# A fifth weight buffer for the experts, laid over idle tables, and four fixed experts instead of two at the head of the order

**Trace summary.** The page is one execution under the profiler, slowest core; times in us unless marked ns, Lnnn a source line. Parts: engine busy times, 40 slices in busy tenths (PEclk is TensorE's granted clock), DMA queues, the critical chain, the costliest instruction groups (busy, mean ns, idle before and its releaser), DMA issues.

```text
span 1511.8 us, 22444 instructions
## 1 busy us (share of the span) xinstructions
PE 1391.0 (92%) x9065; PEld 685.0 (45%) x9065; DVE 587.7 (39%) x1300; ACT 331.2 (22%) x626; POOL 106.2 (7%) x158
## 2 busy tenths in 40 slices
PE   4799898999999999899899988899999999998994
PEld 1345557444444444344444445473444444453441
DVE  1125635333334343333446155353343333333333
ACT  1101423112222122121310334221222212121122
POOL 3400000000000000000221053100000000000002
PEclk9899989999999999999999999999999999999998
DMA  9997744799999999999985445748999999999992
GB/s 327 363 337 246 272 186 169 297 420 419 414 419 419 419 416 417 395 419 418 394 273 198 136 170 179 280 165 360 415 418 416 418 419 419 417 402 421 418 416 112
DMA packets 106249, 514.54 MB, mean 340 GB/s; under 512 B 9578, under 2 KB 10773, under 8 KB 56097
## 3 DMA queue, kind: packets, MB, share of 16 engines
q1 hardware_dynamic: 100112, 498.03, 82.9%
q0 software_dynamic: 6032, 15.06, 3.0%
HBM read 507.68 MB, written 2.24 MB: 337 GB/s over the span
## 4 chain that ended last, share of the span: by engine, by line
PE 73%; DMA 15%; DVE 5%; ACT 3%; SPq 2%; issue 1%; POOL 0%; DVEq 0%; ACTq 0%
PE bank L1143 26%; PE bank L755 11%; DMA big<-in_w_up_dram 11%; PE bank L1166 9%; PE bank L1131 7%; PE bank L1175 6%; PE bank L743 4%; DMA big<-in_w_in_attn_dram 2%; PE bank L1084 1%; DMA big<-in_w_ada_dram 1%; PE bank L770 1%; PE bank L1093 1%; PE bank L723 1%; DMA big<-in_w_down_dram 1%; ACT big L1377 1%
## 5 line engine op out<-in xcount | busy, mean ns | idle before, releaser
L1143 PE MATMUL bank<-big 128*32 128x512 f32 (+2 forms) x2304 | 406.4, 614 | 34.1 <-DMA big<-in_w_up_dram 32.3
L1143 PEld LDWEIGHTS bank<-big 128*32 128x32 f32 (+2 forms) x2304 | 134.6, 128 | 299.7 <-issue 299.7
L1166 PE MATMUL bank<-big 128*32 128x512 f32 (+1 forms) x1152 | 204.4, 597 | 1.3 <-DMA big<-in_w_down_dram 1.3
L755 PE MATMUL bank<-big,hT 128*128 128x512 f32 (+1 forms) x416 | 177.8, 588 | 7.8 <-DMA big<-in_w_in_attn_dram 7.8
L1131 PEld LDWEIGHTS bank<-onehot,big 128*128 128x128 bf16 x2688 | 151.2, 98 | 43.6 <-issue 43.3
L1131 PE MATMUL bank<-onehot,big 128*128 128x128 bf16 x2688 | 168.4, 219 | 0.0
L1448 ACT ACTIVATE big<-bank,sl 128x512 bf16<-128x512 f32 x108 | 74.2, 687 | 360.5 <-PE bank L1166 360.5
L1175 PE MATMUL bank<-big,back 128*128 128x512 bf16 x648 | 149.0, 379 | 0.0
L1892 DVE TENSOR_TENSOR big<-big,bank 128x256 f32<-128x256 f32 x56 | 23.6, 422 | 298.6 <-ACT big L1440 298.6
L1918 DVE SCALAR_TENSOR_TENSOR xn<-bank,sl,big 128x512 f32<-128x512 f32 x108 | 81.1, 751 | 128.8 <-ACT big L1448 128.8
L755 PEld LDWEIGHTS bank<-big,hT 128*128 128x128 f32 x416 | 80.1, 194 | 103.9 <-issue 94.1
(11 more groups left out here) (314 smaller groups left out, 1070.9 us busy)
## 6 DMA issues: line engine op xcount, KB each, us to landing
big<-in_w_gate_dram SPq DMA_DIRECT2D x128, 1024.0 KB, 10.0
big<-in_w_up_dram SPq DMA_DIRECT2D x128, 1024.0 KB, 12.1
big<-in_w_down_dram SPq DMA_DIRECT2D x128, 1024.0 KB, 14.2
big<-in_w_ada_dram SPq DMA_DIRECT2D x23, 2048.0 KB, 12.0
big<-in_w_in_rec_dram SPq DMA_DIRECT2D x8, 2048.0 KB, 11.8
big<-in_w_in_attn_dram SPq DMA_DIRECT2D x4, 2048.0 KB, 16.7
big<-in_w_out_attn_dram SPq DMA_DIRECT2D x2, 2048.0 KB, 11.3
big<-in_w_out_rec_dram SPq DMA_DIRECT2D x2, 2048.0 KB, 11.7
```

Source lines behind the costliest of these rows:

```text
L755: mm = pe.matmul(bk[:, 0:w.shape[2]], hT[:, c, g * P:(g + 1) * P], w[:, c, :], start=(c == 0), stop=(c == KC - 1))
L1143: mm = pe.matmul(gub[r, :], hg[:, b, c, r], gu_slot[RING[l][(n0 + q) % U]][:, :, c, :], start=(c == 0), stop=(c == KC - 1))
L1166: mm = pe.matmul(yb[half][r, :], hsT[:, f, r], d_slot[(n0 + q) % U][:, f, half * 512:(half + 1) * 512], start=(f == 0), stop=(f == 1))
```

**Starting point.**

| what | value |
|---|---|
| median of 3 runs | 1513.34 us |
| the profiled execution | 1513.58 us, span 1511.8 us |
| TensorE (PE) busy | 1391.0 us, 92% of the span |
| VectorE (DVE), ScalarE (ACT) busy | 587.7 us (39%), 331.2 us (22%) |
| moved by DMA | 514.54 MB, mean 340 GB/s |
| chain that ended last | PE 73%, DMA 15%, DVE 5% |
| TensorE idle until a gate or up load came | 32.3 us, 16 times |

**Computes.**

```python
def moe(x, w_router, router_bias, w_gate, w_up, w_down, ws_gate, ws_up, ws_down):
    scores = jax.nn.sigmoid((xt @ w_router).astype(jnp.float32))
    _, idx = lax.top_k(scores + router_bias.astype(jnp.float32), TOP_K)      # 8 of 64
    gate = gate / jnp.sum(gate, axis=-1, keepdims=True) * ROUTE_SCALE
    ...
    def expert_block(args):
        xb, e = args
        hb = jax.nn.silu(xb @ w_gate[e]) * (xb @ w_up[e])                    # 1024 x 256 each
        return hb @ w_down[e]                                                # 256 x 1024
    ...
    shared = (jax.nn.silu(xt @ ws_gate) * (xt @ ws_up)) @ ws_down
    return (routed + shared.astype(jnp.float32)).astype(x.dtype).reshape(shp)
```

**Change tried.** The rings get five buffers. The fifth gate-and-up buffer is a hole of 4096 columns in the tile of constants `cst`, over tables that are idle in the expert phase; those that the second layer's mixer needs again (`dft`, `expo`) are loaded a second time between the layers. The fifth down buffer is the tile `hT`, which holds the layer's input for the router and the shared expert; it is free once the shared expert's gate and up products are done. Four experts are fixed instead of two, and fill steps 0 and 1, which are both T steps now. SyncE's loads at the head of a layer are reordered. The two additions that lifted the fixed experts in the ranking become a table. In the overflow branch `hT` is rebuilt first.

```diff
-U = 4
-SEQUENCE = "TMMTTTTTMTTTTMTTTTMDMMTTMTDQ"
+U = 5
+SEQUENCE = "TTMMTTTTMTTTTMTTTTMDMMTTMTDQ"
-STATIC, DOUBLE = 2, SEQUENCE.count("D")
+STATIC, DOUBLE = 4, SEQUENCE.count("D")
...
-        gu_slot = [big[:, k * 4096:(k + 1) * 4096].rearrange(...) for k in range(U)]
-        d_slot = [big[:, 16384 + k * 2048:16384 + (k + 1) * 2048].rearrange(...) for k in range(U)]
+        gu_slot = [big[:, k * 4096:(k + 1) * 4096].rearrange(...) for k in range(U - 1)]
+        gu_slot += [cst[:, first_of:first_of + HOLE].rearrange(...)]
+        d_slot = [big[:, 16384 + k * 2048:16384 + (k + 1) * 2048].rearrange(...) for k in range(U - 1)]
+        d_slot += [hT[:, :, :].rearrange("p (c k) t -> p c (k t)", c=2)]
...
-        RING = [[FREE[l], 3, SLOT[T["out", l, 0]], SLOT[T["out", l, 1]]] for l in range(2)]
+        RING = [[FREE[l], 3, 4, SLOT[T["out", l, 0]], SLOT[T["out", l, 1]]] for l in range(2)]
...
                 load_down(1, of("w_down", l, 0), d_in[l][1])
+                load_gate_up(ring[2], of("w_gate", l, 1), of("w_up", l, 1), gu_in[l][2])
                 sp.wait_ge(mm_done, tile_job[T["out", l, 0]] + 1)
-                load_gate_up(ring[2], of("w_gate", l, 1), of("w_up", l, 1), gu_in[l][2])
+                load_gate_up(ring[3], of("w_gate", l, 2), of("w_up", l, 2), gu_in[l][3])
+                sp.wait_ge(mm_done, tile_job[T["out", l, 1]] + 1)
+                load_gate_up(ring[4], of("w_gate", l, 3), of("w_up", l, 3), gu_in[l][4])
                 sp.wait_ge(xa_ready, 3 * (l + 1))
                 load_down(2, of("w_down", l, 1), d_in[l][2])
-                sp.wait_ge(mm_done, tile_job[T["out", l, 1]] + 1)
+                load_down(3, of("w_down", l, 2), d_in[l][3])
                 sp.wait_ge(id_ready, l + 1)
-                ids = {}
+                ids = {n: n - 1 for n in range(1, STATIC + 1)}
...
                 def next_down(n):
-                    if n == U:
+                    if n == U - 1:
+                        sp.wait_ge(sh_gu, l + 1)
+                    elif n == U:
                         sp.wait_ge(sh_y, l + 1)
                     elif n > U:
                         sp.wait_ge(y_filled, 2 * (l * NS + OWNER[n - U] + 1))
...
                     for q in range(m):
                         if n0 + q not in ids:
                             next_gate_up(n0 + q, c0 + q)
-                        if n0 + q < U:
-                            next_down(n0 + q)
                     if s + 1 < NS:
                         next_gate_up(STEPS[s + 1][3], STEPS[s + 1][1])
                     for q in range(m):
-                        if n0 + q >= U:
+                        if n0 + q >= U - 1:
                             next_down(n0 + q)
...
                     load_tiles(T["in", 1, 0], T["in", 1, 3], early=range(T["in", 1, 0]))
+                    sp.dma_start(cst[:, mid_cst:end_of], A["cst"][:, mid_cst:end_of]).then_inc(again_in, 16)
...
             def hyena_forward():
+                pe.wait_ge(again_in, 16)
...
-                link(dve.scalar_tensor_tensor(out=key, in0=bk[:, 2 * NE:3 * NE], scalar=float(NE),
-                                              in1=cs("slot", 0, NE), op0=ALU.mult, op1=ALU.subtract))
-                dve.tensor_scalar(key[:, 0:1], key[:, 0:1], 1024.0 * NE, None, ALU.add)
-                dve.tensor_scalar(key[:, 1:2], key[:, 1:2], 512.0 * NE, None, ALU.add).then_inc(key_ready, 1)
+                dve.scalar_tensor_tensor(out=key, in0=bk[:, 2 * NE:3 * NE], scalar=float(NE),
+                                         in1=cs("order"), op0=ALU.mult, op1=ALU.subtract).then_inc(key_ready, 1)
```

More of the change, by code:

```diff
@@ L53, in plan @@
         m = len(WIDTHS[kind])
-        steps += [(kind, column[kind] if i else 0, m, n)]
-        column[kind] += m if i else 0
+        first = i < STATIC // 2
+        steps += [(kind, 2 * i if first else column[kind], m, n)]
+        column[kind] += 0 if first else m
         n += m
@@ L75 @@
 NS = len(STEPS)
+HOLE = 4096
 OWNER = [None] + [s for s, (_, _, m, _) in enumerate(STEPS) for _ in range(m)]
@@ L131, in constants @@
     out["slot"] = np.broadcast_to(np.arange(1, 2 * P + 1), (P, 2 * P))
+    lead = np.array([512 << (STATIC - 1 - i) for i in range(STATIC)])
+    order = np.arange(1, NE + 1)
+    order[0:STATIC] -= lead * NE
+    out["order"] = np.broadcast_to(order, (P, NE))
     out["spread"] = np.repeat((t % ROWS)[:, None] == np.arange(G)[None, :], P, axis=1)
-    caps = np.array([1024 + 64, 512 + 64] + [128] * DOUBLE + [64] * (NE - SMALL - STATIC - DOUBLE) + [32] * SMALL)
+    caps = np.array(list(lead + 64) + [128] * DOUBLE + [64] * (NE - SMALL - STATIC - DOUBLE) + [32] * SMALL)
     out["caps"] = np.broadcast_to(caps, (P, NE))
     out["tok"] = np.stack([t + 1, t + P + 1], axis=1)
-    use = ["ident", "pair", "fold", "spread", "zemb", "window", "rope", "namask", "flip", "dft"]
+    use = ["ident", "pair", "fold", "spread", "zemb", "window", "rope", "namask", "flip", "dft", "expo"]
     out = {k: out[k] for k in use + [k for k in out if k not in use]}
@@ L141, in constants @@
         at += a.shape[1]
+        if k == "expo":
+            at += HOLE - (at - place["spread"][0])
     masks = [((t[:, None] // m) ^ 1) == (t[None, :] // m) for m in LEVELS] + [np.eye(P) > 0]
@@ L225, in trunk_kernel @@
         lmask = sb("lmask", [P, 8 * P], U8)
-        lrem = sb("lrem", [P, D])
         x = sb("x", [P, G, D])
@@ L263, in trunk_kernel @@
         ident = cs("ident")
-        lrest = lrem[:, :]
+        first_of, end_of = place["spread"][0], place["expo"][1]
+        lrest = cst[:, end_of:end_of + D]
         expo = cs("expo").bitcast(BF16)
@@ L309, in trunk_kernel @@
         QK = hT[:, :, :].rearrange("p (b a h) t -> p b a (h t)", b=2, a=2)
-        gu_slot = [big[:, k * 4096:(k + 1) * 4096].rearrange("p (a c f) -> p a c f", a=2, c=KC) for k in range(U)]
-        d_slot = [big[:, 16384 + k * 2048:16384 + (k + 1) * 2048].rearrange("p (c n) -> p c n", c=2) for k in range(U)]
+        gu_slot = [big[:, k * 4096:(k + 1) * 4096].rearrange("p (a c f) -> p a c f", a=2, c=KC) for k in range(U - 1)]
+        gu_slot += [cst[:, first_of:first_of + HOLE].rearrange("p (a c f) -> p a c f", a=2, c=KC)]
+        d_slot = [big[:, 16384 + k * 2048:16384 + (k + 1) * 2048].rearrange("p (c n) -> p c n", c=2) for k in range(U - 1)]
+        d_slot += [hT[:, :, :].rearrange("p (c k) t -> p c (k t)", c=2)]
         xb = wk[:, 4096:7168].bitcast(BF16).rearrange("p (g a c t) -> p g a c t", g=G, a=3, c=KC)
@@ L344, in trunk_kernel @@
         ev_done = sem("ev_done")
-        cst0_in, cst_in, cst2_in = sem("cst0_in"), sem("cst_in"), sem("cst2_in")
+        cst0_in, cst_in, cst2_in, again_in = sem("cst0_in"), sem("cst_in"), sem("cst2_in"), sem("again_in")
         ada3_in = sem("ada3_in")
@@ L385, in trunk_kernel @@
         flag_ready, sh_step = sem("flag_ready"), sem("sh_step")
-        OV = [{k: sem(f"over{l}_{k}") for k in ("in", "gu", "sg", "step", "h", "y", "add")} for l in range(2)]
+        OV = [{k: sem(f"over{l}_{k}") for k in ("in", "gu", "sg", "step", "h", "y", "add", "turn", "hT")} for l in range(2)]
         farg_ready = sem("farg_ready")
@@ L503, in load_tiles @@
                     if n == 9:
-                        sp.dma_start(cst[:, mid_cst:], A["cst"][:, mid_cst:]).then_inc(cst2_in, 16)
+                        sp.dma_start(cst[:, mid_cst:end_of], A["cst"][:, mid_cst:end_of]).then_inc(cst2_in, 16)
+                        sp.dma_start(cst[:, first_of + HOLE:], A["cst"][:, end_of:]).then_inc(cst2_in, 16)
             def load_gate_up(k, wg, wu, s):
@@ L819, in filter_job @@
                     pe.wait_ge(hf_ready, 4)
-                    pe.wait_ge(cst2_in, 16)
+                    pe.wait_ge(cst2_in, 32)
                     m, of = ((0, 0), (2, 1), (3, 0))[i]
@@ L1212, in experts @@
                 with pe.If(pe.value_load(flagi[0:1, 0:1], min_val=0, max_val=1) > 0):
+                    pe.wait_ge(ov["step"], 1)
+                    for k in range(4):
+                        for c in (2 * k, 2 * k + 1):
+                            for g in range(G):
+                                at = c % 2 * 256 + g * P
+                                for a in range(3):
+                                    mm = pe.matmul((gub, tb, yb[0], yb[1])[k][:, at:at + P], xb[:, g, a, c, :], onehot[:, 0, 0, :],
+                                                   start=(a == 0), stop=(a == 2))
+                        mm.then_inc(ov["turn"], 1)
+                    pe.wait_ge(ov["hT"], 4)
                     with pe.Fori(0, NE) as e:
@@ L1978, in then @@
                         dve.wait_ge(ov["step"], n)
+                    then(dve.tensor_copy(onehot[:, 0, 0, :], ident))
+                    for k, bk in enumerate((GUB[l], TB[l], YB[l][0], YB[l][1])):
+                        dve.wait_ge(ov["turn"], k + 1)
+                        dve.tensor_copy(hT[:, 2 * k:2 * k + 2, :], bk[:, :].rearrange("p (c t) -> p c t", c=2)).then_inc(ov["hT"], 1)
```

**Outcome.** Run time stayed within half a per cent, down by 0.49%.

The kernel takes 1505.34 us (median of 5 runs, 1504.46 to 1506.56) against 1512.98 us for the kernel before (5 runs, 1512.21 to 1513.72): ratio 0.9951, 95% interval 0.9936 to 0.9965, so 7.6 us or 0.5% faster. The profiled execution took 1505.29 us with a span of 1503.5 us, 8.3 us less than before.

A forecast was written before the change was run, and what follows sets the result against it. The prediction took the weight stream to bound the expert phases. It summed 2 x 2.5 us for one more load per layer and 3.5 us for later gaps, about 8.5 us: 1505 us, 8 in 10 between 1499 and 1511.

The forecast's parts named there:

- What bounds the expert phases: Expert phases: the weight stream binds, DMA full at 419 GB/s past a layer's first steps; TensorE needs 16.1 us per two-expert step.
- Where the extra load comes from: Head of each layer: the two extra fixed experts net one more load, 1.05 MB, 2.5 us per layer, not six.
- The full stream from the end of step 1: Each layer: the stream is full once step 1 ends (1038.16 us); 18 MB loaded by then instead of 17 MB.
- Closing the later gaps: Later expert phases: the deeper ring closes most gaps, 2 to 3 us in the first layer, 1 to 2 in the second.
- The head: Start of each layer's weight stream, before it is full: one more load in, 2.5 us gained per layer.
- The reload costs nothing: Between the layers: reloading 0.9 MB of tables costs nothing, since TensorE isn't waiting for weights there.
- The other side: Slower, chance 0.05: a fixed expert over 64 tokens triggers dense overflow, about 1990 us; or reload delays second-layer projections, 1508 us.

**Why the prediction came out on the time, and where its steps failed.**

The prediction gave 1505 us, 1499 to 1511, and the kernel took 1505.34 us. The main cause of the gain is the fifth buffer, which by itself is worth 12.7 us; the four fixed experts with their order of steps and loads, which the prediction credited, take 4.2 us of that back. That the sum met the time to 0.3 us is in part luck, since its gaps were too small by half and it left out losses of about the same size.

- **What bounds the expert phases: right, within limits.** The weight stream was said to be the bound, so that a load brought in before it is full is worth 2.5 us. With the fifth buffer alone 2.1 and 2.2 MB more were in 60 us after the phase's first product, and the phases were 7.0 and 7.4 us shorter; with the whole change 1.0 and 1.3 MB, and 4.8 and 5.2 us; with four fixed experts alone 1.1 and 0.9 MB less, and the phases were 1.6 and 2.2 us longer. TensorE's step of two experts stayed at 16.1 us throughout.
- **Where the extra load comes from: wrong.** The prediction credited the net of one load per layer to the two extra fixed experts, held back by down loads that queue behind a wait. With five buffers, but two fixed experts, the old order of steps and the old place of the first down loads, the kernel took 1501.1 us: 12.7 us less than before (ratio 0.9921) and 4.2 us less than the changed kernel. With four fixed experts and their new order, but four buffers, it took 1521.3 us, 0.57% more than before. In the issue order of the second layer's loads, when the gate and up products of step 1 end, the fifth buffer alone has seven pairs of gate and up and five downs in (19 loads), the whole change seven and four (18), the kernel before six and five (17), the four fixed experts alone six and four (16). So the buffer brings a pair, and the fixed experts with their order cost a down load at either number of buffers. Whether the fixing itself, the order of the steps or the place of the down loads costs it is not shown, as the runs changed them together. The seventh pair also left earlier than said: by 1016.86 us, with the release of step 0, where the prediction named that of step 1 too.
- **The full stream from the end of step 1: right for this kernel only.** The down loads behind the wait were named as what keeps the gain at one load instead of more. Issued ahead of the wait they brought 3.15 MB forward from 1020 to 1040 us and lost 2.64 MB of it from 1040 to 1060 us, since no gate and up buffer was free before step 2's products; the kernel took 1503.4 us, 2 us less, not the 15 us that three loads per layer would be. The point from which the stream is full moves with what was loaded ahead of it.
- **Closing the later gaps: right in kind, too small.** 3.5 us were put down for both layers. The stream rose from 415 and 416 GB/s to 420 over 360 us in each layer, worth 4.0 and 3.2 us, 7.2 us in all. All kernels with five buffers show 420 there, those with four 415 or 416.
- **What was not in the sum.** The head (2.4 and 3.0 us, for 2.5 each in the prediction) and the gaps make 6.4 and 6.3 us per phase, and 4.8 and 5.2 us came out. The difference is nearly all at the end of the stream, 1.8 us in the first layer and 1.0 us in the second: there, in the second layer, the kernel before falls from its full rate to nothing in about 3 us, the changed one in about 6.5 us, at 205 to 330 GB/s for most of it. Another 1.7 us was lost outside the phases, 0.6 us ahead of the first and 1.1 us between them. So the terms of the sum measured 12.7 us instead of 8.5, and 4.4 us that it did not have brought the span's gain back to 8.3.
- **The reload costs nothing: right for the time, not for the path to it.** It did delay the second mixer's small tables by 2.5 us and TensorE's frequency products by a wait of 1.28 us. With the reload moved the wait was 0.17 us and TensorE 1.2 us ahead, until a longer stretch at a granted clock of 0.50 (893 to 899 us) took that back; the kernel took 1505.5 us, the same.
- **The other side** (an expert of more than 64 tokens in a fixed place, at 1990 us, or the reload, at 1508 us) did not come.

**What to carry to other kernels.**

When a stream of weights is the bound, count the loads that are in when its last hole closes, and what each buffer's release lets out; a load brought forward while no buffer is free behind it only moves the hole (3.15 MB forward, 2.64 MB given back). Fixing work so that its data can be fetched early and adding a buffer look like one idea and are worth testing apart: here the buffer alone took 1501.1 us, both together 1505.3 us, and the fixed work alone 1521.3 us against 1513 before.

**What the runs showed of the hardware that was not expected.**

A stream that seemed full was not quite. Over 360 us the DMA's busy share was 1.01 with four buffers as with five, and still the rate was 415 to 416 GB/s with four and 420 with five. Short slices show the gaps that this mean hides: before, the 40 us from 600 us hold 254, 246 and twice 180 GB/s in 4 of their slices of 1 us, and after none under 369. The deeper ring keeps more loads waiting in the queues (18.2 us from the issue of a gate load to its landing for 10.0 before); that this is what closes the gaps is inferred. The Trainium skill, "DMA: Bandwidth & Descriptors", section "Where 436 GB/s comes from", puts the ceiling of the 16 ports into the on-chip buffer at 435 GB/s; the 420 GB/s of this trace are 97% of that, an estimate from the page's figure. The same section lets the memory's side, about 358 GB/s per core, bind a load from memory; the 420 GB/s measured here are above that, and the measurement decides.

The deeper queue also ends less evenly. The DMA view of the changed kernel from 1462 to 1478 us, in 40 slices of 0.4 us (busy tenths, then GB/s):

```profile
DMA  9999999999999999976846565455321000000000
GB/s 389 492 389 389 430 471 389 389 451 430 389 410 492 389 389 451 430 307 266 328 205 246 246 266 246 205 246 225 164 82 82 41 41 0 0 0 0 0 0 0
```

and that of the kernel before from 1474 to 1488 us, in slices of 0.35 us:

```profile
DMA  9999989999989989999753221100000000000000
GB/s 421 421 445 445 398 375 398 445 492 421 445 374 421 398 351 421 492 398 398 328 234 164 94 117 47 47 23 23 0 0 0 0 0 0 0 0 0 0 0 0
```

After the change the busy share is at 4 to 6 tenths from 1470 to 1473 us, 2 us and more ahead of the end, as if about half of the 16 engines had run dry; the view does not show them singly. From 1468.8 us on, 1.28 MB took 6.4 us, 3.4 us longer than at 420 GB/s; before, the last 0.38 MB took 3.15 us, 2.2 us longer. The kernel with four fixed experts and four buffers also ends in 2 to 3 us, the others with five buffers in 6 to 7 us. The Trainium skill, same page, section "Why a DMA increments its semaphore by 16 and not by 1", says that a DMA runs on up to 16 engines "that finish independently", and that only the full count means that all has landed; the uneven end of this trace agrees. Why a deeper queue makes it longer is not shown.
